# Feed-forward first layer: weight tiles of one half, 512 columns wide, and four gate then four up products

## The chip, the cores and the metric

One Trainium2 chip, all eight cores. Each core computes one half of the sequence of one of four samples; the cores do not exchange data. The metric is the device time of the slowest core in microseconds, the median over runs.

## The reference, cut to what matters

```python
x = x + g1 * (y[:, CTX_LEN:] @ w_out[layer])
x = x + g2 * swiglu(modulate(rms_norm(x, norm_ffn_g[layer]), sh2, sc2),
                    w_ffn_in[layer], w_ffn_out[layer])
return rms_norm(x, final_g)

def swiglu(h, w_in, w_out):
    gate, up = jnp.split(h @ w_in, 2, axis=-1)
    return (jax.nn.silu(gate) * up) @ w_out
```

D_MODEL is 1024 and D_FF is 2816, so `w_ffn_in` has 5632 columns: 2816 of gate, then 2816 of up. Ahead of this stands the mixer (gated DeltaNet and retention), whose output is `y`. Each core has 2048 rows in the feed-forward part.

## The kernel before, in words

The program is written by hand for each engine: TensorE (PE), ScalarE (ACT), VectorE (DVE), GpSimd (POOL) and SyncE (SP) each run a fixed list of instructions, and semaphores order them against each other. An engine that waits holds up everything behind that wait on the same engine. `Engine` (its lines 89, 107, 110, 113, 122, 128, 129, 132 and 147 stand in the profile as the line of every instruction) puts each wait on the instruction that follows it.

**The feed-forward part** works on four groups of 512 rows, each of four blocks of 128 rows. For one group it computes `hT` times `w_fi` in 22 slices of 128 columns of the hidden dimension. A slice j has a gate product and an up product, each of eight 128x128x512 matmuls into one PSUM bank: gate j into bank 4 + j % 2, up j into bank 6 + j % 2. ACT takes the Silu of the gate bank into `sg[j % 3]`, and DVE multiplies the up bank by it into `aT[j]`. PE may write gate j only when Silu j - 2 is done (`f_sg`), and up j only when multiplication j - 2 is done (`f_aT`), since each half has two banks. Then the down product: for each of four blocks, two halves of 22 matmuls with `wfo` (`w_fo` times g2), to which DVE adds the residual (`x2`), ACT takes the sum of squares, and DVE writes `ob`, which SP stores.

**Between the slices** of group g stands the work that makes the input of group g + 1: per block `pe_outproj` (16 matmuls, the mixer's output projection), `dve_x1` (residual), `act_norm` (sum of squares, Ln, Exp: other activation tables than Silu), `dve_xn` (scale), `pe_normT` (eight transposes), `act_h2T` and `dve_h2T` (modulate into `yT`). In the trace PE's rows bank<-yT,hT are the gate and up products, bank<-hT,yT and bank<-rwk,yT the output projection, bank<-idb,hT the transposes and bank<-wfo the down product.

**The first-layer weights** come over POOL's queue, q0, which casts them from float32 in HBM to bfloat16 in one of three buffers `wst` (pieces of `hT`). A tile t holds 256 columns of gate and 256 of up, for two slices; it is loaded by two DMAs of 1024 pieces each (256 columns, 1 KB in HBM, 512 B in SBUF). All 22 slices of a group are 11 tiles, and each group loads them again. Tile t + 3 is issued when PE is done with tile t. The first three tiles are issued by `pool_outs`, inside the loop of the retention's outputs, in its steps 2, 4 and 6 of the second pass; in that loop POOL also computes `q01`, `qtok`, `kd` and `ry` (in the trace q<-kqT, qtok<-rts, kd<-kown, vring<-of), which PE waits for.

**The second-layer weights** are made once, in group 0: SP loads 22 tiles of `w_fo` (512 KB, float32) over its own queue, q1, into two buffers `ob`, and DVE multiplies each by `g2row` into `wfo`. Load j is issued when multiplication j - 2 is done. DVE does one of them behind each of the 22 slices. All queues share the same 16 DMA engines.

Of the kernel before, what the change touches and what calls it, by code (L numbers as in the profile page):

```python
# [7 lines left out]
BF16 = mybir.dt.bfloat16  # L8
# [10 lines left out]
DFF = 2816  # L19
# [186 lines left out]
def build():  # L206
# [26 lines left out]
    with top:  # L233
# [127 lines left out]
        wst = [hT[:, :, c:c + 512].rearrange("p k (h x) -> p k h x", h=2) for c in (1792, 1280, 768)]  # L361
# [9 lines left out]
        sg = [SB(top, "sg%d" % i, [128, 512], BF16) for i in range(3)]  # L371
# [101 lines left out]
        def post_done(x):  # L473

            return tok if pb[x][0] == "v" else ss_ok

# [804 lines left out]

        def pe_ffn(pe):
# [4 lines left out]
            for grp in range(4):  # L1287
                pe.wait_ge(*f_ha.at(grp * 4 + 3))
                pe.wait_ge(*f_hd.at(grp * 4 + 3))
                for j in range(22):  # L1290
                    t = grp * 11 + j // 2
                    if j % 2 == 0:
                        pe.wait_ge(*d_wst[t % 3].at(t))
                    if j >= 2:
                        pe.wait_ge(*f_sg.at(grp, j - 2))
                    elif grp >= 1:
                        pe.wait_ge(*f_sg.at(grp - 1, 20 + j))
                    for k in range(8):
                        m = pe.matmul(banks[4 + j % 2][:, :], wst[t % 3][:, k, 0, (j % 2) * 128:(j % 2 + 1) * 128], yT[:, k, (3 - grp) * 512:(4 - grp) * 512], k == 0, k == 7)
                    m.then_inc(*ffg.up((grp, j)))  # L1300
                    if j >= 2:
                        pe.wait_ge(*f_aT.at(grp, j - 2))
                    elif grp >= 1:
                        pe.wait_ge(*f_aT.at(grp - 1, 20 + j))
                    for k in range(8):
                        m = pe.matmul(banks[6 + j % 2][:, :], wst[t % 3][:, k, 1, (j % 2) * 128:(j % 2 + 1) * 128], yT[:, k, (3 - grp) * 512:(4 - grp) * 512], k == 0, k == 7)
                    m.then_inc(*ffu.up((grp, j), ("wst", t)))
                    if grp < 3 and j in (2, 6, 10, 14):
                        pe_outproj(pe, grp * 4 + 4 + (j - 2) // 4)
                    if grp < 3 and j in (6, 10, 14, 18):  # L1310
                        pe_normT(pe, grp * 4 + 4 + (j - 6) // 4)
# [438 lines left out]
        def act_ffn(act):  # L1750
# [4 lines left out]
            for grp in range(4):  # L1755
                for j in range(22):
                    act.wait_ge(*ffg.at(grp, j))
                    act.activation(sg[j % 3][:], banks[4 + j % 2][:, :], AF.Silu).then_inc(*f_sg.up((grp, j)))
                    if grp < 3 and j in (4, 8, 12, 16):
                        act_norm(act, grp * 4 + 4 + (j - 4) // 4)  # L1760
# [954 lines left out]
```

## Time and profile before

| | |
|---|---|
| median of 3 runs | 1720.45 us (1720.04 to 1720.99) |
| the profiled execution | 1732.41 us |
| span of its slowest core, core 6 | 1730.9 us |
| spans of the eight cores | 1705.3 to 1730.9 us |
| granted TensorE clock, by core | 0.948 to 0.972 |
| PE busy over the span | 1562.8 us, 90% |
| DVE, ACT, POOL busy | 1005.1, 784.6, 614.0 us |
| DMA data, HBM read | 136.67 MB, 181.65 MB |
| feed-forward part on core 6 (first gate product to last down product) | 1207.1 to 1724.1 us |

A share of busy time is a mean over stages with different limits. The mixer, up to about 1207 us, and group 0 of the feed-forward part differ from the groups behind it. The stretches to look at are the retention's output loop (1112 to 1180 us), group 0 (1207 to 1351 us) and the starts of the groups behind it. Spans are those of one execution, whose device time is 1.5 us above the span of its slowest core.

### The profile page before, as it was taken

How to read it: one execution, taken by the hardware profiler on the slowest of the kernel's cores; microseconds unless marked ns; L12 is line 12 of the kernel's file. 1: busy time of each engine (PE TensorE's matmuls, PEld its weight loads, DVE VectorE, ACT ScalarE, POOL GpSimd, SP SyncE). 2: the span in 40 equal slices, each digit the busy share in tenths (PEclk: the TensorE clock that was granted, in tenths of full speed). 3: DMA queues.
4: the chain of work that ended last, by engine and by line, in shares of the span. 5: the costliest groups of instructions: out<-in, count | busy, mean ns of one | idle time of the engine just before them, and what ended most of it. 6: DMA issues, size and time to landing. Idle time of an engine off the chain costs nothing. (4 is left out here: it accounts for less than half of the span.)

```text
span 1730.9 us, 35485 instructions; the slowest of 8 cores (1705.3 to 1730.9 us)
## 1 busy us (share of the span) xinstructions
PE 1562.8 (90%) x14019; PEld 992.3 (57%) x14174; DVE 1005.1 (58%) x2568; ACT 784.6 (45%) x2199; POOL 614.0 (35%) x843
## 2 busy tenths in 40 slices
PE   6698899999999998998979989876989999999998
PEld 1465576667666766556658767763434444444443
DVE  0584678987898789756844683795443232232222
ACT  0563456665666566443542471375331352351211
POOL 1131554454445444323335666672210121121110
PEclk9799999999999998999978878998999999999999
DMA  9861001000100000336320211334999787796791
GB/s 269 248 151 13 8 8 14 8 2 8 14 8 2 2 9 26 98 102 152 92 29 1 26 25 42 106 50 98 193 202 177 122 114 129 122 115 104 108 112 49
DMA packets 155685, 136.67 MB, mean 79 GB/s; under 512 B 22272, under 2 KB 138624, under 8 KB 155520
## 3 DMA queue, kind: packets, MB, share of 16 engines
q0 software_dynamic: 117808, 55.68, 27.2%
q1 hardware_dynamic: 37712, 78.70, 13.9%
q8 instruction: 114, 1.87, 0.4%
q14 instruction: 51, 0.42, 0.1%
HBM read 181.65 MB, written 8.39 MB: 110 GB/s over the span
## 5 line engine op out<-in xcount | busy, mean ns | idle before, releaser
L138 DVE CAST_PREDICATED yT<-lm,bank 128x256 bf16<-128x256 uint8 (+1 forms) x728 | 281.1, 408 | 118.4 <-PE bank L107 116.4
L107 PE MATMUL bank<-yT,hT 128*128 128x512 bf16 x1379 | 308.3, 381 | 10.4 <-DMA hT<-w_fi 6.8
L107 PEld LDWEIGHTS bank<-yT,hT 128*128 128x128 bf16 x1408 | 137.6, 98 | 175.0 <-issue 14.5
L147 POOL DMA_DIRECT2D hT<-w_fi x88 | 77.9, 890 | 403.2 <-PE bank L107 403.2
L107 PE MATMUL bank<-hT,wqk 128*128 128x512 bf16 (+2 forms) x670 | 184.7, 366 | 3.0 <-DVE kT L132 0.8
L107 PEld LDWEIGHTS bank<-yT,Xs 128*128 128x128 bf16 x1248 | 106.2, 98 | 101.7 <-ACT Xs L116 58.0
L116 ACT CAST Xs<-bank 128x128 bf16<-128x128 f32 x624 | 143.6, 271 | 43.9 <-PE bank L107 39.3
L107 PE MATMUL bank<-yT,Xs 128*128 128x64 bf16 x1248 | 146.3, 195 | 14.0 <-ACT Xs L116 12.9
L113 ACT ACTIVATE sg<-bank 128x512 bf16<-128x512 f32 x88 | 52.6, 598 | 221.9 <-PE bank L107 221.7
L107 PE MATMUL bank<-rwk,hT 128*128 128x256 bf16 x1088 | 144.9, 300 | 5.6 <-DVE rts L122 5.6
L122 DVE TENSOR_TENSOR hT<-bank,sg 128x512 bf16<-128x512 f32 x64 | 44.2, 691 | 173.8 <-PE bank L107 146.8
L107 PE MATMUL bank<-yT,Mn 128*128 128x64 bf16 x1248 | 126.5, 196 | 12.8 <-DVE yT L138 4.2
L107 PEld LDWEIGHTS bank<-rwk,hT 128*128 128x128 bf16 x1088 | 115.3, 107 | 27.1 <-DVE rts L122 5.7
L116 ACT CAST yT<-bank 128x256 bf16<-128x256 f32 (+2 forms) x188 | 86.4, 460 | 90.0 <-PE bank L107 88.2
L107 PE MATMUL bank<-Xs,yT 128*128 128x64 bf16 x1040 | 123.9, 194 | 0.0
L107 PE MATMUL bank<-wfo,hT 128*128 128x512 bf16 x502 | 115.0, 379 | 0.5
L107 PEld LDWEIGHTS bank<-yT,Mn 128*128 128x128 bf16 x1248 | 82.5, 99 | 50.5 <-DVE yT L138 32.1
L122 DVE TENSOR_TENSOR rts<-bank,cs_sb 128x256 f32<-128x256 f32 x200 | 70.6, 415 | 64.2 <-PE bank L107 61.3
L122 POOL TENSOR_TENSOR Ks<-ktg,neG 128x256 bf16<-128x256 bf16 x104 | 63.7, 612 | 108.1 <-DVE ktg L119 103.4
L107 PE MATMUL bank<-yT,g 128*128 128x512 bf16 (+2 forms) x361 | 94.9, 380 | 3.8 <-DVE zs L132 2.3
L113 ACT ACT_TABLE_LOAD x72 | 92.4, 1283 | 7.5 <-PE bank L107 5.3
L107 PEld LDWEIGHTS bank<-Xs,yT 128*128 128x128 bf16 x1040 | 80.5, 99 | 24.9
(249 smaller groups left out, 3378.1 us busy)
## 6 DMA issues: line engine op xcount, KB each, us to landing
hT<-w_fi POOLq DMA_DIRECT2D x88, 512.0 KB, 8.5
xt<-xs SPq DMA_DIRECT2D x34, 512.0 KB, 9.4
ob<-w_fo SPq DMA_DIRECT2D x22, 512.0 KB, 7.9
hT<-ada_w SPq DMA_DIRECT2D x8, 1024.0 KB, 16.5
kT<-ada_w SPq DMA_DIRECT2D x8, 1024.0 KB, 6.2
vtok<-ada_w SPq DMA_DIRECT2D x8, 1024.0 KB, 6.3
out<-ob SPq DMA_DIRECT2D x16, 512.0 KB, 2.8
wqk<-w_in POOLq DMA_DIRECT2D x16, 256.0 KB, 6.0
```

The source lines that it names most:

```text
L107: return self.carry(self.real.matmul(out, lhsT, rhs, start=start, stop=stop)) if self.real else Nothing()
L113: return self.carry(self.real.activation(out, in_, func, **kw)) if self.real else Nothing()
L116: return self.carry(self.real.copy(out, in_)) if self.real else Nothing()
L122: return self.carry(self.real.tensor_tensor(out, a, b, op)) if self.real else Nothing()
L138: return self.carry(self.real.copy_predicated(out, mask, data)) if self.real else Nothing()
L147: return self.real.dma_start(out=out, in_=in_)
```

## The change

Tiles of `wst` now hold 512 columns of one half: gate columns of four slices (even t) or up columns of four slices (odd t). A group has six blocks of slices (four slices, the last two), so 12 tiles, of which the last two hold 256 columns. One DMA loads a tile: 1024 pieces of 512 columns (2 KB in HBM, 1 KB in SBUF), or of 256 columns in the last block. PE computes the four gate products of a block, then the transposes and the output projection of the next group's blocks, then the four up products. ACT does four Silus, then `act_h2T` and `act_norm`; `sg` has six buffers. DVE does its four multiplications after the modulation and the residual, and in group 0 two multiplications of `w_fo` ahead of them and one behind each of the first two. Nothing else differs.

```diff
-        wst = [hT[:, :, c:c + 512].rearrange("p k (h x) -> p k h x", h=2) for c in (1792, 1280, 768)]
+        wst = [hT[:, :, c:c + 512] for c in (1792, 1280, 768)]
...
-        sg = [SB(top, "sg%d" % i, [128, 512], BF16) for i in range(3)]
+        sg = [SB(top, "sg%d" % i, [128, 512], BF16) for i in range(6)]
...
+        fblocks = [range(j, min(j + 4, 22)) for j in range(0, 22, 4)]
...
+        def pe_ffgate(pe, grp, b, js):
+            t = grp * 12 + 2 * b
+            pe.wait_ge(*d_wst[t % 3].at(t))
+            for j in js:
+                if j >= 2:
+                    pe.wait_ge(*f_sg.at(grp, j - 2))
+                elif grp >= 1:
+                    pe.wait_ge(*f_sg.at(grp - 1, 20 + j))
+                for k in range(8):
+                    m = pe.matmul(banks[4 + j % 2][:, :], wst[t % 3][:, k, j % 4 * 128:(j % 4 + 1) * 128], yT[:, k, (3 - grp) * 512:(4 - grp) * 512], k == 0, k == 7)
+                m.then_inc(*ffg.up((grp, j), ("wst", t)))
...
+                for b, js in enumerate(fblocks):
+                    pe_ffgate(pe, grp, b, js)
+                    if grp < 3 and 1 <= b <= 4:
+                        pe_normT(pe, grp * 4 + 3 + b)
+                    if grp < 3 and b < 4:
+                        pe_outproj(pe, grp * 4 + 4 + b)
+                    pe_ffup(pe, grp, b, js)
...
+                for b, js in enumerate(fblocks):
+                    for j in js:
+                        act.wait_ge(*ffg.at(grp, j))
+                        act.activation(sg[j % 6][:], banks[4 + j % 2][:, :], AF.Silu).then_inc(*f_sg.up((grp, j)))
+                    if grp < 3 and 1 <= b <= 4:
+                        act_h2T(act, grp * 4 + 3 + b)
+                    if grp < 3 and b < 4:
+                        act_norm(act, grp * 4 + 4 + b)
...
+        def dve_wfo(dve, j):
+            dve.wait_ge(*d_ob[j % 2].at("wfo", j))
+            dve.tensor_tensor(wfo[:, j, :], ob[j % 2][:], g2row[:], ALU.mult).then_inc(*wfo_ok.up(j))
...
+                    half = len(js) // 2
                     if grp == 0:
+                        for j in js[:half]:
+                            dve_wfo(dve, j)
+                    if grp < 3 and 1 <= b <= 4:
+                        dve_h2T(dve, grp * 4 + 3 + b)
+                    if grp < 3 and b < 4:
+                        dve_x1(dve, grp * 4 + 4 + b)
+                    for n, j in enumerate(js):
+                        dve.wait_ge(*f_sg.at(grp, j))
+                        dve.wait_ge(*ffu.at(grp, j))
+                        dve.tensor_tensor(aT[j], banks[6 + j % 2][:, :], sg[j % 6][:], ALU.mult).then_inc(*f_aT.up((grp, j)))
+                        if grp == 0 and n < half:
+                            dve_wfo(dve, js[half + n])
+                    if grp < 3 and b < 4:
+                        dve_xn(dve, grp * 4 + 4 + b)
...
-            for t in range(3, 44):
-                pool.wait_ge(*ffu.at("wst", t - 3))
+            for t in range(3, 48):
+                pool.wait_ge(*(ffu if t % 2 == 0 else ffg).at("wst", t - 3))
                 pool_wst(pool, t)
 
         def pool_wst(pool, t):
-            for half in range(2):
-                c = half * DFF + (t % 11) * 256
-                pool.dma_start(wst[t % 3][:, :, half, :], wfiv[:, :, c:c + 256]).then_inc(*d_wst[t % 3].dma(t))
+            b, half = t % 12 // 2, t % 2
+            js = fblocks[b]
+            c = half * DFF + js[0] * 128
+            pool.dma_start(wst[t % 3][:, :, 0:len(js) * 128], wfiv[:, :, c:c + len(js) * 128]).then_inc(*d_wst[t % 3].dma(t))
```

`pe_ffup` is `pe_ffgate` with tile `grp * 12 + 2 * b + 1`, banks 6 and 7, `f_aT` in the place of `f_sg` and `ffu` in the place of `ffg`.

PE at the start of group 0, before: 48 matmuls are six products, x64 is eight, and four rows of bank<-hT,yT and bank<-rwk,yT are one output projection.

```order
L107 MATMUL bank<-yT,hT 128x512 x48
L107 MATMUL bank<-hT,yT 128x512 x4
L107 MATMUL bank<-rwk,yT 128x512 x4
L107 MATMUL bank<-hT,yT 128x512 x4
L107 MATMUL bank<-rwk,yT 128x512 x4
L107 MATMUL bank<-yT,hT 128x512 x64
L107 MATMUL bank<-hT,yT 128x512 x4
L107 MATMUL bank<-rwk,yT 128x512 x4
L107 MATMUL bank<-hT,yT 128x512 x4
L107 MATMUL bank<-rwk,yT 128x512 x4
L110 MATMUL bank<-idb,hT 128x128 x8
```

The same place after the change:

```order
L107 MATMUL bank<-yT,hT 128x512 x32
L107 MATMUL bank<-hT,yT 128x512 x4
L107 MATMUL bank<-rwk,yT 128x512 x4
L107 MATMUL bank<-hT,yT 128x512 x4
L107 MATMUL bank<-rwk,yT 128x512 x4
L107 MATMUL bank<-yT,hT 128x512 x64
L110 MATMUL bank<-idb,hT 128x128 x8
L107 MATMUL bank<-hT,yT 128x512 x4
L107 MATMUL bank<-rwk,yT 128x512 x4
L107 MATMUL bank<-hT,yT 128x512 x4
L107 MATMUL bank<-rwk,yT 128x512 x4
```

The first output projection now stands behind four products and not six, and the transposes stand ahead of the projection of their block.

DVE at the start of group 0, before: hT<-bank,sg is the multiplication of a slice, wfo<-ob,g that of a tile of `w_fo`, x1b<-bank,x1b the residual.

```order
L122 TENSOR_TENSOR hT<-bank,sg 128x512
L122 TENSOR_TENSOR wfo<-ob,g 128x1024
L122 TENSOR_TENSOR hT<-bank,sg 128x512
L122 TENSOR_TENSOR wfo<-ob,g 128x1024
L122 TENSOR_TENSOR hT<-bank,sg 128x512
L122 TENSOR_TENSOR wfo<-ob,g 128x1024
L122 TENSOR_TENSOR hT<-bank,sg 128x512
L122 TENSOR_TENSOR wfo<-ob,g 128x1024
L122 TENSOR_TENSOR x1b<-bank,x1b 128x512 x2
```

The same place after the change:

```order
L122 TENSOR_TENSOR wfo<-ob,g 128x1024 x2
L122 TENSOR_TENSOR x1b<-bank,x1b 128x512 x2
L122 TENSOR_TENSOR hT<-bank,sg 128x512
L122 TENSOR_TENSOR wfo<-ob,g 128x1024
L122 TENSOR_TENSOR hT<-bank,sg 128x512
L122 TENSOR_TENSOR wfo<-ob,g 128x1024
L122 TENSOR_TENSOR hT<-bank,sg 128x512 x2
L128 TENSOR_SCALAR hT<-x1b,fss 128x8x128
L122 TENSOR_TENSOR wfo<-ob,g 128x1024 x2
```

Two tiles of `w_fo` now come ahead of the first multiplication of a block of slices, and one behind each of the first two; the last two follow each other.

POOL in the retention's output loop, at the first tile of `w_fi`, before (x2 is the two DMAs of one tile):

```order
L122 TENSOR_TENSOR kd<-kown,kds 128x512
L122 TENSOR_TENSOR vring<-of,rzs 128x512
L147 DMA hT<-w_fi 128x8x256 x2
L122 TENSOR_TENSOR q<-kqT,arow 128x512 x2
L122 TENSOR_TENSOR qtok<-rts 128x4x64 x2
```

The same place after the change:

```order
L122 TENSOR_TENSOR kd<-kown,kds 128x512
L122 TENSOR_TENSOR vring<-of,rzs 128x512
L147 DMA hT<-w_fi 128x8x512
L122 TENSOR_TENSOR q<-kqT,arow 128x512 x2
L122 TENSOR_TENSOR qtok<-rts 128x4x64 x2
```

One DMA is issued where two were, ahead of the same work.

## Rows read from the trace of the kernel before

**Rows 1.** The page of the profiled execution, its first line.

```profile
span 1730.9 us, 35485 instructions; the slowest of 8 cores (1705.3 to 1730.9 us)
```

**Rows 2.** Waits of PE, 1200 to 1731 us: us in total, times, longest.

```profile
PE bank L107 <- DMA hT<-w_fi: 6.8, 4, 4.6
```

**Rows 3.** PE in order of time: start, us, operation, [idle before, releaser].

```profile
1274.74 5.12 PE L107 MATMUL bank<-yT,hT 128*128 128x512 bf16 x15 [4.60 <-DMA hT<-w_fi]
...
1299.18 0.61 PE L110 MATMUL bank<-idb,hT 128*128 128x128 bf16 x8 [1.61 <-DVE hT L128]
...
1317.37 0.38 PE L107 MATMUL bank<-wfo,aTb 128*128 128x512 bf16 x1 [2.22 <-DVE wfo L122]
...
1350.82 10.52 PE L107 MATMUL bank<-yT,hT 128*128 128x512 bf16 x47
1361.18 1.03 PE L107 MATMUL bank<-hT,yT 128*128 128x512 bf16 x4
...
1364.63 13.98 PE L107 MATMUL bank<-yT,hT 128*128 128x512 bf16 x63
...
1382.34 2.97 PE L107 MATMUL bank<-yT,hT 128*128 128x512 bf16 x13
...
1480.38 5.99 PE L107 MATMUL bank<-yT,hT 128*128 128x512 bf16 x26
```

**Rows 4.** The chain of waits: start us, us, what.

```profile
1207.14 11.94 PE bank L107 x49
...
1219.13 10.74 PE bank L107 x49
...
1287.86 1.23 DVE wfo L122
...
1315.99 1.24 DVE wfo L122
```

**Rows 5.** DMA from 1275 to 1316 us: packets, MB, share; median us to landing.

```profile
q0 software_dynamic: 8260, 4.16, 88.7%
q1 hardware_dynamic: 1119, 4.06, 30.7%
...
ob<-w_fo SPq DMA_DIRECT2D x7, 512.0 KB, 8.0
```

**Rows 6.** DMA from 1480 to 1580 us, the GpSimd queue.

```profile
q0 software_dynamic: 22386, 11.29, 90.1%
```

**Rows 7.** DMA from 857.5 to 867 us, the GpSimd queue (long pieces).

```profile
q0 software_dynamic: 288, 1.11, 65.8%
```

**Rows 8.** DMA from 120 to 170 us, the GpSimd queue (short pieces).

```profile
q0 software_dynamic: 2080, 0.52, 12.6%
```

**Rows 9.** DMA issues from 1100 to 1200 us: KB each, median us to landing.

```profile
hT<-xo SPq DMA_DIRECT2D x4, 512.0 KB, 3.3
```

**Rows 10.** POOL in order of time, last output loop of the retention.

```profile
1150.06 1.16 POOL L122 TENSOR_TENSOR vring<-of,rzs 128x512 bf16<-128x512 f32 x1 [1.92 <-DVE of L129]
1151.17 1.82 POOL L147 DMA_DIRECT2D hT<-w_fi  x2
...
1159.36 1.16 POOL L122 TENSOR_TENSOR vring<-of,rzs 128x512 bf16<-128x512 f32 x1 [1.73 <-DVE of L129]
...
1167.04 1.16 POOL L122 TENSOR_TENSOR vring<-of,rzs 128x512 bf16<-128x512 f32 x1 [1.92 <-DVE of L129]
```

**Rows 11.** PE in order of time in the same loop.

```profile
1155.54 0.27 PE L107 MATMUL bank<-vown,qkm 128*128 128x128 bf16 x1 [2.77 <-POOL q L122]
```

**Rows 12.** Descriptor writing on POOL, 128-column weight loads: ns min/median/max.

```profile
L147 POOL DMA_DIRECT2D wqk<-w_in x16: 876/937/963, 33.5 to 614.7; - x16
```

**Rows 13.** ACT in order of time where the second group starts.

```profile
1353.44 1.28 ACT L113 ACT_TABLE_LOAD   x1
1354.73 0.60 ACT L113 ACTIVATE sg<-bank 128x512 bf16<-128x512 f32 x1
```

**Rows 14.** Instructions on the tile sg: ns min/median/max, first and last start.

```profile
L122 DVE TENSOR_TENSOR hT<-bank,sg x64: 676/692/693, 1211.8 to 1665.4; 128x512 bf16<-128x512 f32 x64
```

More of the change, by code:

```diff
@@ L1280, in pe_normT, with pe_ffup @@
             m.then_inc(*f_tr.up(blk))
+        def pe_ffgate(pe, grp, b, js):
[9 more added lines that the diff above has]
+                m.then_inc(*ffg.up((grp, j), ("wst", t)))
+        def pe_ffup(pe, grp, b, js):
+            t = grp * 12 + 2 * b + 1
+            pe.wait_ge(*d_wst[t % 3].at(t))
+            for j in js:
+                if j >= 2:
+                    pe.wait_ge(*f_aT.at(grp, j - 2))
+                elif grp >= 1:
+                    pe.wait_ge(*f_aT.at(grp - 1, 20 + j))
+                for k in range(8):
+                    m = pe.matmul(banks[6 + j % 2][:, :], wst[t % 3][:, k, j % 4 * 128:(j % 4 + 1) * 128], yT[:, k, (3 - grp) * 512:(4 - grp) * 512], k == 0, k == 7)
+                m.then_inc(*ffu.up((grp, j), ("wst", t)))
         def pe_ffn(pe):
@@ L1289, in pe_ffn @@
                 pe.wait_ge(*f_hd.at(grp * 4 + 3))
[L1290 to L1311, printed above, removed]
+                for b, js in enumerate(fblocks):
[5 more added lines that the diff above has]
+                    pe_ffup(pe, grp, b, js)
                 if grp < 3:
@@ L1755, in act_ffn @@
             for grp in range(4):
[L1756 to L1760, printed above, removed]
-                    if grp < 3 and j in (7, 11, 15, 19):
-                        act_h2T(act, grp * 4 + 4 + (j - 7) // 4)
+                for b, js in enumerate(fblocks):
+                    for j in js:
+                        act.wait_ge(*ffg.at(grp, j))
[4 more added lines that the diff above has]
+                        act_norm(act, grp * 4 + 4 + b)
                 for bb in range(4):
@@ L2310, in dve_ffn @@
             for grp in range(4):
[L2311 to L2314 removed]
+                for b, js in enumerate(fblocks):
+                    half = len(js) // 2
                     if grp == 0:
[L2316 to L2323 removed]
+                        for j in js[:half]:
[12 more added lines that the diff above has]
+                        dve_xn(dve, grp * 4 + 4 + b)
                 for bb in range(4):
```

12 lines of the change are left out of this document (removed).

## The prediction

> **What bounds the kernel now.** I read the spans first: the profiled execution took 1732.4 us, with a span of 1730.9 us on its slowest core [rows 1]. I then took the stretch that the change touches and asked which wait ends last. From the second group on, PE runs gate, up and down products without a gap: group 1 lasts from 1350.82 to 1480.38, 129.6 us [rows 3]. Group 0 has the same matmuls and lasts from 1207.14 to 1350.82, 143.7 us [rows 3, 4], so it loses 14.1 us. The parts: 6.8 us of waiting for tiles of w_fi in four places [rows 2]; the 15 matmuls behind the longest of these take 5.12 us where 15 at the usual pace take about 3.3, 1.8 us [rows 3]; the first 49 matmuls take 11.94 us where the next take 10.74, 1.2 us [rows 4]; 2.2 us for the last tile of wfo, 1.6 us for a scaled block that DVE delivers late [rows 3]; 0.5 us unassigned. Two flows run together there, the tiles of w_fi on q0 and of w_fo on q1; in group 0 the DMA engines are the bound, elsewhere PE. One more stretch counts: the retention's output loop, where PE waits 2.77 us for POOL's q, just in the step in which POOL writes the descriptors of a w_fi tile [rows 11].
>
> **Part 1, POOL issues one DMA for two.** In the loop POOL is in the circle PE, ACT, DVE, POOL, PE. The step with a tile's two DMAs lasts 9.30 us (1150.06 to 1159.36), the next 7.68 us (1159.36 to 1167.04) [rows 10]: 1.82 us of issuing cost 1.62 us, nearly all in the open. Does one DMA of twice the bytes cost as much as two? A load of 128 columns, with 1024 pieces like these, takes 0.937 us [rows 12] at half the bytes, and here one of two takes 0.91; so the cost goes by pieces, and a tile costs 0.91. The bounds are 0.91 and 1.82 us. Half of 1.62, three times: **-2.4 us** (0 if it went by bytes). Everything up to the feed-forward part comes earlier by this.
>
> **Part 2, the tiles of w_fi.** The price of a piece from q0's shares: 12.6% of 50 us on 16 engines over 2080 pieces is 48 ns at 256 B in SBUF [rows 8]; 90.1% of 100 us over 22386 is 64.4 ns at 512 B [rows 6]; 65.8% of 9.5 us over 288 is 347 ns at 3.9 KB [rows 7]. A 1 KB piece has no row. Carrying on the line of the first two gives 97 ns, between the last two 108 ns, against 129 ns for two old pieces: a tile takes 0.75 to 0.84 of the time. In group 0 a q0 piece takes 70.4 ns (88.7% of 41 us over 8260) and a load on q1 of 512 KB 1.6 us [rows 5]. While PE does eight products, an output projection and the transposes, 17.7 us (1364.63 to 1382.34) [rows 3], the DMA engines have two tiles of 9.0 us, four loads of w_fo and one residual block, 26.2 us; the two shares sum to 1.19 [rows 5], so 22.0 us: 4.3 us behind per block of slices. Over some 4.5 blocks that is 19 us, of which 8.6 us came through to PE (the waits and the slow restart), so the lead of the three buffers is worth about 10 us. After: 13.6 to 15.1 plus 8.2, over 1.19, is 18.3 to 19.6 us, 0.6 to 1.9 behind, at most 8 us in all. That is inside the lead. I put **1.0 us** of remaining waits where 8.6 were (bounds 0 and 8.6).
>
> The Trainium skill speaks against this part: "DMA: Bandwidth & Descriptors", section Specifications, gives 512 B as the least transfer for line rate, which the old pieces already have. The trace does not agree on this queue: 512 B in 64.4 ns is 8 B/ns, 3.9 KB in 347 ns is 11 B/ns [rows 6, 7].
>
> **Part 3, the chain of w_fo.** Each of the two ob buffers goes round: load, multiplication by DVE, next load. Landing is 8.0 us by the median here [rows 5], the multiplication 1.23 us; three turns from 1287.86 to 1315.99 took 9.4 us each [rows 4]. I take 9.3. Before, DVE takes a tile behind every slice. Now the turns are tied to the block: one on top, one behind the first multiplication, so a block lasts at least two turns, 18.6 us. When the second tile is late, DVE stands at it; queued behind is its second multiplication, and PE's fourth up product waits for that bank. PE's block is 17.7 us; block 4 has no output projection (3.45 us, 1361.18 to 1364.63 [rows 3]) and is 14.3 us. Block 1 is covered: DVE multiplies the first two tiles before the first slice, some 6 us earlier. Blocks 2 and 3 stall 0.9 each, block 4 stalls 4.3: **6.1 us**. It replaces the 2.2 and 1.6 us. In the last block the down product reaches tile 21 only after 11 us, enough for a turn.
>
> Group 0 then loses 0.5 + 1.2 + 1.0 + 6.1 = 8.8 us for 14.1: **-5.3 us**.
>
> **Part 4, the starts of groups 1 to 3.** The third gate product waits for the first Silu. So far two up products lie between, and it begins 6.9 us into the group. Now it would begin after two products, 3.45 us in, at 1354.27. ACT has just normed the last output: its table load begins at 1353.44, the first Silu at 1354.73, ends 1355.33 [rows 13]. None of that hangs on the gate product, so PE waits 1.06 us, and the later gates are fine. Three starts: **+3.2 us**.
>
> **Part 5, edits at nothing.** Within a phase of four, a bank is needed again 1.73 us after its product ends, not 3.45. Silu takes 0.60 us [rows 13] and starts under 0.2 us after the product: 0.9 us are left. A DVE multiplication of 0.69 us [rows 14] leaves as much. act_norm holds two table loads of 1.28 us [rows 13], one pass over 1024 columns and small ones; I estimate 5 us, twice the loads. It lies beside four up products and two gates, 10.4 us; the modulation lies beside the projection. Without that cover norm would cost up to 5 us per block. PE's matmuls, in number and size, don't change.
>
> **Sum.** -2.4 - 5.3 + 3.2 = -4.5 us. For the profiled execution 1732.4 becomes 1727.9; the median of the runs shown lies 12 us lower at 1720.45, and the same terms give **1716.0 us**, its own range 1713 to 1719.5.
>
> **Rivals.** *A, w_fo lands sooner.* A load of 512 KB with q0 idle lands in 3.3 us [rows 9], with q0 busy in 8.0: 4.7 us come from sharing. If that shrinks with q0's work (13.6 + 8.2 for 26.2), landing is 7.2 us, a turn 8.5; only block 4 stalls, 2.7 us, and no tile of w_fi is late: group 0 loses 4.4, -9.7 + 3.2 - 2.4 = -8.9, **1711.6 us**. For it: q0 idles at times. Against: q0 is still busy most of a block.
>
> *B, w_fo lands later, the other side.* The engines alternate between the queues by pieces; those of q0 grow from 70 to some 110 ns, and what a load of w_fo stands behind grows. If all 4.7 us grew as 110 to 70, landing would be 10.7 us, a turn 12.1, and blocks 2 to 4 would stall 22.9: 1731.7 us, the far end. At 9.7 us (turn 11.1) they stall 16.9 us: group 0 +4.5, in all +5.3, **1725.8 us**. Place: DVE at its third tile of a block, and PE's fourth up product. The point: from a landing of 8.7 us the change gains nothing, from about 9.3 it is slower by over 0.2%. Against: w_fi is no longer always behind. The skill (same page, Queues, rings and completion order) says that an engine alternates between queues by packet and drains one whole; longer packets then speak for B, and no row shows the packet's size.
>
> *C, the rate of w_fi goes by bytes.* Then 8.6 us of waiting stay, blocks 2 and 3 are hidden in them, block 4 still stalls: 0.5 + 1.2 + 8.6 + 4.3 = 14.6, +0.5 + 3.2 - 2.4 = +1.3, **1721.8 us**. The rule quoted above would give this. The 48, 64.4 and 347 ns speak against it.
>
> *D, the banks come free too late.* If the way over ACT or DVE is 0.1 us too long in each of 44 phases of four: +4.4 to -4.5, about 1720.4; at 0.2 us 1724.8. Only the 0.9 us above would have to be wrong.
>
> **The numbers.** Forecast 0.36, A 0.26, B 0.19, C 0.14, D 0.05. The likeliest is 1716.0. The range that leaves out 2 in 10: from 1709.5 (A, with landing a little under 7 us) to 1726 (B at 9.7 us); beyond lie B's far end and A's. 0.2%, 3.4 us, is about what a measurement can tell from no change. Faster than 1717.0: A and two thirds of the forecast's own, 0.50. Within: the rest of it, C, a little of B and D, 0.29. Slower than 1723.9: 0.21.
>
> **What would show it.** The loop step with a tile of w_fi lasts 8.5 us, and PE's wait for q there is under 2.5 us. In group 0 w_fi waits of PE sum to 1 us or less. PE waits for DVE before the fourth up product of blocks 2 to 4, the longest in block 4, about 4 us. PE waits 1.0 us at the third gate product of groups 1 to 3, for ACT. Group 0 lasts 138 to 139 us, groups 1 and 2 130.6. q0 pieces of 1 KB take 97 to 108 ns by the shares. Wrong would be: a landing of w_fo above 8.7 us; waits on banks in every block of groups 1 to 3; a POOL issue of 1.8 us.

## The result and the profile after

The kernel with the change takes 1715.42 us (median of 6 runs) where the kernel before, run beside it, takes 1720.82 us: a ratio of 0.9967 (95% interval 0.9956 to 0.9979). By the ratio that is 5.7 us less, with 3.6 to 7.6 us as the interval. Both were timed again later: 1717.22 us, ratio 0.9964 (0.9949 to 0.9979), and the kernel before, as one of the kernels under test, 1.0008 (0.9998 to 1.0018). The forecast was 1716.0 us. In some executions the cores of one die run at a lower granted clock and take longer (one of the six, 1843.43 us, has four cores at 0.85 to 0.87); the ratios, and the means over the cores' spans given below, leave such executions out, the medians do not.

The page of the changed kernel: its span, the descriptor writing for the tiles of w_fi, the GpSimd queue over the whole kernel and the landing of both weight flows.

```profile
span 1712.8 us, 35450 instructions; the slowest of 8 cores (1703.2 to 1712.8 us)
...
q0 software_dynamic: 76208, 55.68, 24.6%
...
L147 POOL DMA_DIRECT2D hT<-w_fi x48 | 46.2, 963 | 436.0 <-PE bank L107 436.0
...
hT<-w_fi POOLq DMA_DIRECT2D x40, 1024.0 KB, 10.9
...
ob<-w_fo SPq DMA_DIRECT2D x22, 512.0 KB, 8.3
```

The same 55.68 MB arrive in 76208 pieces, where before there were 117808; 963 ns is the mean of one write of descriptors. The slowest core is now core 4, and the profiled execution took 1714.45 us. The slowest core differs from execution to execution and the eight spans lie 10 us apart (in the profiled execution of before 26 us, as its cores 6 and 7, at a granted clock of 0.95, began group 0 16 and 21 us behind the mean of the others), so below I compare lengths of stages, not ends.

The output loop of the retention, POOL in order of time on core 4, to be laid beside [rows 10], and PE's wait for q, beside [rows 11].

```profile
1135.42 1.16 POOL L122 TENSOR_TENSOR vring<-of,rzs 128x512 bf16<-128x512 f32 x1 [1.93 <-DVE of L129]
1136.52 0.94 POOL L147 DMA_DIRECT2D hT<-w_fi  x1
...
1144.25 1.15 POOL L122 TENSOR_TENSOR vring<-of,rzs 128x512 bf16<-128x512 f32 x1 [2.13 <-DVE of L129]
...
1151.93 1.16 POOL L122 TENSOR_TENSOR vring<-of,rzs 128x512 bf16<-128x512 f32 x1 [1.92 <-DVE of L129]
```

```profile
1140.02 0.22 PE L107 MATMUL bank<-vown,qkm 128*128 128x128 bf16 x1 [1.89 <-POOL q L122]
```

One write of 1 MB costs 0.94 us where two of 512 KB cost 1.82. The step with a tile lasts 8.83 us (1135.42 to 1144.25) where it lasted 9.30; the wait for q is 1.89 us where it was 2.77. The three steps with a tile went from 10.27, 9.30 and 8.30 us to 9.80, 8.83 and 7.62.

PE on core 4 from 1190 us: first the sum of its waits (us in total, times, longest), then the rows at which they stand, which answer to [rows 2, 3].

```profile
PE bank L107 <- DMA hT<-w_fi: 3.9, 2, 3.2
PE bank L107 <- ACT sg L113: 2.9, 3, 1.0
...
PE bank L107 <- DVE hT L122: 1.4, 1, 1.4
```

```profile
1191.35 8.06 PE L107 MATMUL bank<-yT,hT 128*128 128x512 bf16 x31 [2.13 <-DVE yT L129]
...
1262.82 1.90 PE L107 MATMUL bank<-yT,hT 128*128 128x512 bf16 x8 [1.43 <-DVE hT L122]
1265.39 7.07 PE L107 MATMUL bank<-yT,hT 128*128 128x512 bf16 x31 [0.68 <-DMA hT<-w_fi]
...
1276.12 15.44 PE L107 MATMUL bank<-yT,hT 128*128 128x512 bf16 x63 [3.22 <-DMA hT<-w_fi]
...
1329.39 3.62 PE L107 MATMUL bank<-yT,hT 128*128 128x512 bf16 x16
1333.96 3.63 PE L107 MATMUL bank<-yT,hT 128*128 128x512 bf16 x16 [0.95 <-ACT sg L113]
...
1460.07 3.62 PE L107 MATMUL bank<-yT,hT 128*128 128x512 bf16 x15
1464.64 3.63 PE L107 MATMUL bank<-yT,hT 128*128 128x512 bf16 x16 [0.95 <-ACT sg L113]
```

Group 0 lasts from 1191.35 to 1329.39, 138.0 us, and group 1 to 1460.07, 130.7 us. In group 0 one wait for DVE stands at 1262.82, at the fourth up product of block 3, and two for w_fi stand around block 4; the 63 matmuls behind the long one take 15.44 us where 63 take 13.98 [rows 3], 1.5 us of slow restart. At the start of groups 1 and 2 (and 3, not shown) PE stands 0.95 us for ACT, at the third gate product.

ACT on core 4 at that place, beside [rows 13]: the norm of the last output ends, the table load begins at 1332.01, the first Silu at 1333.30.

```profile
1331.55 0.44 ACT L113 ACTIVATE oss<-oss 128x1 f32<-128x1 f32 x2
1332.01 1.28 ACT L113 ACT_TABLE_LOAD   x1
1333.30 1.08 ACT L113 ACTIVATE sg<-bank 128x512 bf16<-128x512 f32 x2
```

The DMA of 60 us in group 0 (packets, MB, share of 16 engines; median us to landing), first the kernel before on its core 6, then the changed one on core 4, over the same numbers of the clock.

```profile
q0 software_dynamic: 11023, 5.56, 78.9%
q1 hardware_dynamic: 1761, 6.43, 32.3%
...
ob<-w_fo SPq DMA_DIRECT2D x12, 512.0 KB, 7.9
```

```profile
q0 software_dynamic: 6710, 6.44, 78.4%
q1 hardware_dynamic: 1744, 6.36, 30.9%
...
ob<-w_fo SPq DMA_DIRECT2D x11, 512.0 KB, 8.5
```

At the same share q0 moves 6.44 MB where it moved 5.56: 117 us of engine time per MB for 136, 14% less. The two windows do not lie at the same place of group 0, which core 6 began at 1207.14 and core 4 at 1191.35. I therefore also took 24 to 84 us behind the first gate product on each of the eight cores: in the mean the share of q0 falls from 85.7% to 78.2%, its data rise from 6.0 to 6.5 MB, a MB takes 116 us for 137, and the sum of the two shares falls from 1.18 to 1.09. A piece of before takes 78.9% x 60 x 16 / 11023 = 68.7 ns. After, 6710 pieces of 960 B in the mean are some 5870 of 1 KB and 840 of 512 B; with 68.7 ns for the short ones, a long one takes 118 ns, against 137 for two. The DMA engines are still full: in both kernels the shares of the two queues sum to 1.09 or more. Beside PE-bound groups, from 1460 to 1560 us, the GpSimd queue of the changed kernel shows this:

```profile
q0 software_dynamic: 10886, 9.94, 71.0%
```

There a piece of 1 KB takes 115 ns by the same working (with 64.4 ns for the short ones [rows 6]), against 129 for two, 11% less.

DVE on core 4 in group 0: the multiplications of w_fo and what queues behind them.

```profile
1252.05 1.23 DVE L122 TENSOR_TENSOR wfo<-ob,g 128x1024 bf16<-128x1024 f32 x1 [4.71 <-DMA ob<-w_fo]
1254.23 1.22 DVE L122 TENSOR_TENSOR wfo<-ob,g 128x1024 bf16<-128x1024 f32 x1 [0.95 <-DMA ob<-w_fo]
...
1260.93 1.22 DVE L122 TENSOR_TENSOR wfo<-ob,g 128x1024 bf16<-128x1024 f32 x1 [2.27 <-DMA ob<-w_fo]
1262.07 0.68 DVE L122 TENSOR_TENSOR hT<-bank,sg 128x512 bf16<-128x512 f32 x1
1264.12 1.22 DVE L122 TENSOR_TENSOR wfo<-ob,g 128x1024 bf16<-128x1024 f32 x1 [1.36 <-DMA ob<-w_fo]
...
1270.75 1.22 DVE L122 TENSOR_TENSOR wfo<-ob,g 128x1024 bf16<-128x1024 f32 x1 [3.55 <-DMA ob<-w_fo]
1274.13 1.22 DVE L122 TENSOR_TENSOR wfo<-ob,g 128x1024 bf16<-128x1024 f32 x1 [2.15 <-DMA ob<-w_fo]
```

DVE waits for every tile of w_fo, and the turn of a buffer lasts 8.9 to 10.0 us (1252.05 to 1260.93, 1264.12 to 1274.13). The block's first tile to the next block's first is 18.7 us, two turns. At 1260.93 the order that the prediction described is to be seen: tile first, then the product (1262.07) whose bank PE's fourth up product waits for.

To even out the cores I read the length of each group (first gate product to first gate product; the last one to the last down product) on all eight, and the waits of PE within group 0. Means over eight cores, in us:

| kernel | median, ratio to before (95%) | group 0 (least to most) | groups 1, 2 | last | waits in group 0: w_fi / DVE |
|---|---|---|---|---|---|
| before | 1720.82 | 143.5 (141.0 to 146.9) | 129.56 | 114.45 | 8.1 / 2.0 |
| before, again | 1722.75, 1.0008 (0.9998 to 1.0018) | 144.0 (141.2 to 148.2) | 129.56 | 114.45 | 9.2 / 0.9 |
| the change | 1715.42, 0.9967 (0.9956 to 0.9979) | 138.3 (136.5 to 140.2) | 130.69 | 115.25 | 3.1 / 1.6 |
| the change, again | 1717.22, 0.9964 (0.9949 to 0.9979) | 138.3 (137.3 to 142.7) | 130.69 | 115.25 | 3.0 / 2.0 |
| E1, tiles by two DMAs | 1722.64, 0.9996 (0.9972 to 1.0020) | 142.0 (139.5 to 145.9) | 130.69 | 115.89 | 7.3 / 0.7 |
| E2, mixed first block | 1715.18, 0.9955 (0.9942 to 0.9967) | 137.9 (136.2 to 139.9) | 129.56 | 114.83 | 3.0 / 1.3 |
| E3, tile issued earlier | 1711.86, 0.9946 (0.9933 to 0.9958) | 137.1 (136.0 to 138.1) | 130.69 | 115.25 | 2.0 / 2.4 |
| E4, no loads of w_fo | 1708.59, 0.9926 (0.9911 to 0.9941) | 131.7 (130.5 to 132.5) | 130.69 | 115.25 | 0 / 0 |
| E5, before with E3's edit | 1721.67, 0.9976 (0.9965 to 0.9986) | 147.0 (144.3 to 151.8) | 129.56 | 116.14 | 10.1 / 1.8 |
| E6, E2 and E3 together | 1716.16, 0.9937 (0.9921 to 0.9953) | 139.5 (137.3 to 142.9) | 129.56 | 115.22 | 3.8 / 1.8 |
| E7, half of each w_fi tile in group 0 | 1709.02, 0.9906 (0.9893 to 0.9919) | 131.4 (130.5 to 132.1) | 130.69 | 115.36 | 0 / 0 |
| E8, three buffers for w_fo | 1718.24, 0.9956 (0.9945 to 0.9967) | 139.9 (138.4 to 142.3) | 130.69 | 115.32 | 5.4 / 0 |
| E9, E3 and the last norm deferred | 1711.04, 0.9937 (0.9912 to 0.9962) | 138.0 (135.6 to 142.0) | 129.56 | 114.13 | 2.7 / 1.9 |

Kernels were timed in three calls on three chips (E1 to E4; E5 to E8; E9 and the two repeats), the kernel before at a median of 1722.03, 1726.36 and 1722.04 us in them. Ratios go by the runs of the own call; medians of different calls are not to be subtracted. Lengths of group 0 carry the chip too: the kernel before took 4 us more in the second call than in the others, and E3 and E6, with the same order and pieces in group 0, differ by 2.4 us (137.1 and 139.5).

### The profile page after: what moved, and what is told of

Same layout as the page of the kernel before. It is cut to its first block and busy times, and to the rows that moved or that the text cites. A ratio compares the mean times of both kernels' runs of the same rounds, so it can differ in the third digit from the quotient of the medians.

```text
span 1712.8 us, 35450 instructions; the slowest of 8 cores (1703.2 to 1712.8 us)
## 1 busy us (share of the span) xinstructions
PE 1539.6 (90%) x14019; PEld 977.1 (57%) x14174; DVE 1003.4 (59%) x2568; ACT 784.5 (46%) x2199; POOL 581.6 (34%) x803
## 3 DMA queue, kind: packets, MB, share of 16 engines
q0 software_dynamic: 76208, 55.68, 24.6%
## 5 line engine op out<-in xcount | busy, mean ns | idle before, releaser
L147 POOL DMA_DIRECT2D hT<-w_fi x48 | 46.2, 963 | 436.0 <-PE bank L107 436.0
L116 ACT CAST Xs<-bank 128x128 bf16<-128x128 f32 x624 | 143.5, 271 | 45.7 <-PE bank L107 40.9
L107 PE MATMUL bank<-rwk,hT 128*128 128x256 bf16 x1088 | 131.6, 282 | 5.6 <-DVE rts L122 5.6
L107 PEld LDWEIGHTS bank<-rwk,hT 128*128 128x128 bf16 x1088 | 108.9, 101 | 21.0 <-DVE rts L122 5.7
```

The source lines that it names most:

```text
L107: return self.carry(self.real.matmul(out, lhsT, rhs, start=start, stop=stop)) if self.real else Nothing()
L116: return self.carry(self.real.copy(out, in_)) if self.real else Nothing()
L147: return self.real.dma_start(out=out, in_=in_)
```

## The experiments

**E1. The pieces alone.** The order of the change stays, but each tile of w_fi comes by DMAs of 256 columns, with pieces and count as before.

```diff
-            pool.dma_start(wst[t % 3][:, :, 0:len(js) * 128], wfiv[:, :, c:c + len(js) * 128]).then_inc(*d_wst[t % 3].dma(t))
+            for x in range(0, len(js) * 128, 256):
+                pool.dma_start(wst[t % 3][:, :, x:x + 256], wfiv[:, :, c + x:c + x + 256]).then_inc(*d_wst[t % 3].dma(t))
```

> The changed kernel with one thing undone: each full tile of w_fi is loaded by two DMAs of 256 columns (1 KB in HBM, 512 B in SBUF) and not by one of 512; the order of all products, Silus and multiplications stays as changed. Theory P (the longer pieces make group 0 shorter): group 0, 138.3 us on the mean of the eight cores after the change and 143.5 before, goes back to 142 to 144 us, and with the loop steps back at 9.3 us for a tile the time is 1720 to 1722 us. Rival O (the new order does it: two w_fo tiles ahead of the first slice, other places for the projections): group 0 stays at 138 to 139 us and only the loop's 1.6 us come back, 1717 us.

Measured: 1722.64 us, ratio 0.9996, and nothing is left of the gain. The loop steps are back at 10.27, 9.30 and 8.30 us. Group 0 lasts 142.0 us, with waits for w_fi on its slowest core as in the kernel before (us in total, times, longest; then the two queues from 1215 to 1275 us):

```profile
PE bank L107 <- DMA hT<-w_fi: 9.2, 4, 4.8
```

```profile
q0 software_dynamic: 11497, 5.80, 83.3%
q1 hardware_dynamic: 1728, 6.29, 32.9%
```

A piece takes 69.6 ns, as before. Against E2 and E3 of the same call (137.9 and 137.1 us, whose group 0 is the changed kernel's), the long pieces are worth 4.1 to 4.9 us of group 0. What the new order is worth stays open. The 143.5 and 144.0 us of the kernel before would leave it 1.5 to 2.0, but they come from other chips, and the differences between chips are as large. The last group also waits again: 115.89 us.

**E2. The starts of groups 1 to 3.** PE does two gate and two up products before the other two gates in the first block of these groups, and DVE its first two multiplications ahead of x1.

```diff
-                    pe_ffgate(pe, grp, b, js)
+                    mixed = grp >= 1 and b == 0
+                    pe_ffgate(pe, grp, b, js[:2] if mixed else js)
+                    if mixed:
+                        pe_ffup(pe, grp, b, js[:2])
+                        pe_ffgate(pe, grp, b, js[2:])
...
-                    pe_ffup(pe, grp, b, js)
+                    pe_ffup(pe, grp, b, js[2:] if mixed else js)
...
-                    if grp < 3 and b < 4:
+                    if grp < 3 and b < 4 and not (grp >= 1 and b == 0):
                         dve_x1(dve, grp * 4 + 4 + b)
                     for n, j in enumerate(js):
+                        if 1 <= grp < 3 and b == 0 and n == 2:
+                            dve_x1(dve, grp * 4 + 4 + b)
```

> The changed kernel, but in the first block of groups 1 to 3 PE does gate 0, gate 1, up 0, up 1, gate 2, gate 3, projection, up 2, up 3, and DVE does the first two multiplications ahead of the residual. Theory (the third gate product waits for a Silu that ACT can only start after the norm of the last output): the three waits of 0.95 us for ACT go, groups 1 and 2 last 129.6 us again and not 130.7, the last 114.1 to 114.3, and the time is 3.4 us under the changed kernel, about 1712 us. Rival: the wait only moves to up 2, whose bank needs the first multiplication behind that Silu, or to the second half of the tile, and groups 1 and 2 stay above 130.2 us, 1714 to 1716 us.

Measured: 1715.18 us, ratio 0.9955. That interval overlaps the one of the change, so the gain is read from the stages. PE on its slowest core runs over the start of group 1 without a gap, 48 matmuls in one row:

```profile
1327.35 1.46 PE L107 MATMUL bank<-wfo,aTb 128*128 128x512 bf16 x6
1328.65 10.52 PE L107 MATMUL bank<-yT,hT 128*128 128x512 bf16 x48
```

Groups 1 and 2 are back at 129.56 us, so the wait for ACT was the whole of the added 1.13 us each. The last group is at 114.83 and not at the 114.13 that it takes with no wait (E9): on four of eight cores 1.0 to 1.5 us of waiting for w_fi appear in it, some 22 us after its start, at the first up product of the second block. The cause is probably that gates 2 and 3 come two up products later, so that the first tile's buffer comes free 3.45 us later; the tile that PE waits for is the one loaded into that buffer. This is argued from the order, and not shown by an edit; E9, which leaves PE's order as it is, has no such wait. The waits take 0.7 us of the gain back.

**E3. Where POOL writes the descriptors.** The tile is issued behind POOL's work of the step and ahead of the wait for the scaled rows (xn), where POOL stands idle.

```diff
+                if p and i in (2, 4, 6):
+                    pool.wait_ge(*r_z.at(p, i - 1))
+                    pool_wst(pool, i // 2 - 1)
                 n = i - 2
...
                     pool.tensor_tensor(ry, of[n % 2], rzs[n % 3][:], ALU.mult).then_inc(*r_y.up((p, n)))
-                if p and i in (2, 4, 6):
-                    pool.wait_ge(*r_z.at(p, i - 1))
-                    pool_wst(pool, i // 2 - 1)
```

> The changed kernel, but in the retention's output loop POOL issues the tile of w_fi behind q01, qtok and kd, where it has been idle for 1.9 us waiting for DVE, and not behind ry. Theory (issuing lies in the circle PE, ACT, DVE, POOL): the loop steps with a tile, 9.80, 8.83 and 7.62 us, go to 8.7, 7.7 and 7.0 us, 2.5 to 3 us in all, about 1712.5 us. Rival (a step with a tile is longer because the tile's data moves, or because of where DVE and PE are by then): the steps stay within 0.2 us and so does the time.

Measured: 1711.86 us, ratio 0.9946. POOL in the loop on its slowest core, core 2:

```profile
1133.40 0.94 POOL L147 DMA_DIRECT2D hT<-w_fi  x1
1135.38 1.15 POOL L122 TENSOR_TENSOR vring<-of,rzs 128x512 bf16<-128x512 f32 x1 [1.04 <-DVE of L129]
1143.06 1.16 POOL L122 TENSOR_TENSOR vring<-of,rzs 128x512 bf16<-128x512 f32 x1 [1.92 <-DVE of L129]
...
1150.76 1.15 POOL L122 TENSOR_TENSOR vring<-of,rzs 128x512 bf16<-128x512 f32 x1 [1.05 <-DVE of L129]
1157.65 1.15 POOL L122 TENSOR_TENSOR vring<-of,rzs 128x512 bf16<-128x512 f32 x1 [2.12 <-DVE of L129]
```

The idle time in front of vring shrinks from 1.93 to 1.04 us by the 0.94 us of writing, and the steps last 8.65, 7.68 and 6.89 us: 1.15, 1.15 and 0.73 less than with the change, 3.0 us in all. The first two are as long as the steps without a tile behind them, 8.66 and 7.70 us: no part of the issue is in the open there.

**E4. What w_fo costs w_fi.** Of the 22 loads of w_fo only the first two are made, and the multiplications reuse them.

```diff
-            for j in range(2, 22):
-                sp.wait_ge(*wfo_ok.at(j - 2))
-                sp.dma_start(ob[j % 2][:], wfov[:, j, :]).then_inc(*d_ob[j % 2].dma(("wfo", j)))
...
-            dve.wait_ge(*d_ob[j % 2].at("wfo", j))
+            dve.wait_ge(*d_ob[j % 2].at("wfo", j % 2))
```

> The changed kernel without 20 of the 22 loads of w_fo (DVE multiplies the first two tiles again and again, so wfo is wrong and 11.5 MB are not read). Left out: those loads alone. Theory W (group 0 loses its time to the sharing of the DMA engines by w_fi and w_fo, and to the chain of w_fo): PE waits for neither, group 0 lasts 131 to 132 us (129.6 + 1.2 at the slow start + 0.5) for 138.3, the time is 1708 to 1709 us. Rival: the tiles of w_fi are late by themselves, and waits for w_fi of 2 us or more stay; group 0 lasts over 133 us.

Measured: 1708.59 us, group 0 131.7 us, with no wait left in it on any core. From 1215 to 1275 us q0 is at the same share, in stretches with pauses between them, and a tile lands in half the time that it takes beside w_fo (19.3 us on core 4 of the change):

```profile
q0 software_dynamic: 7456, 6.91, 77.5%
...
hT<-w_fi POOLq DMA_DIRECT2D x5, 1024.0 KB, 10.5
```

So the late tiles of w_fi come from the DMA engines' time and not from POOL's. The two chains stop here together, so this run does not say which held PE.

**E5. E3's edit in the kernel before.** The same three lines moved there.

> The kernel before, with only POOL's two DMAs of a w_fi tile moved behind q01, qtok and kd in the retention's output loop. Theory: issuing lies in the loop's circle, so its steps of 10.27, 9.30 and 8.30 us become those of the changed kernel with the same move, 8.65 us, 7.7 us and 6.9 us (two DMAs are 1.82 us, just inside POOL's idle 1.9 us): 4.6 us, 1716 us. Rival (1.82 us do not fit into the idle time once DVE is done earlier): steps of 9.0 to 9.2 and 8.0 to 8.2 us, 1718 us.

Measured: 1721.67 us, ratio 0.9976 (0.9965 to 0.9986). The steps with a tile go from 10.27, 9.30 and 8.30 to 8.40 to 8.64, 7.68 and 6.88 us; the two steps between them grow by 0.13, and the five together lose 4.5 to 4.8 us. 0.24% of 1726.36 is 4.1 us. Group 0 took 147.0 us here and the last group 116.14, more than in any other run, with no profile of the unedited kernel on this chip beside them. But the mean over the eight cores' spans is 4.8 us below that of the kernel before in the same call (1714.4 and 1719.2 us), as much as the loop gained. And the kernel before has a mean of 1714.1 to 1714.9 us in the other two calls, 4 to 5 us less than here. So the long groups belong, by this reckoning, to the chip, and next to nothing was given back.

**E6. E2 and E3 together.**

> The changed kernel with both edits that were run apart: gate and up products mixed in the first block of groups 1 to 3, and POOL's tile issued behind q01, qtok and kd. If the two gains add up: groups 1 and 2 at 129.6 us, loop steps of 8.65, 7.7 and 6.9 us, 6 us under the changed kernel, 1709 to 1710 us. If the mixed order costs in group 3, where three of eight cores waited 1.0 to 1.5 us for a tile of w_fi, 1710.5 to 1711.5 us.

Measured: 1716.16 us, ratio 0.9937 (0.9921 to 0.9953). Both gains are there: steps of 8.65, 7.67 and 6.88 us, groups 1 and 2 of 129.56 us. So is the price of the mixed block, up to 2.8 us of w_fi waits on one core in the last group, which lasts 115.22 us. E3 alone has 0.9946 in its call; the two intervals overlap.

**E7. Less of w_fi, or a shorter wait for w_fo?** Of group 0's twelve tiles those that are loaded while it runs, 3 to 11, are loaded by half.

```diff
-            pool.dma_start(wst[t % 3][:, :, 0:len(js) * 128], wfiv[:, :, c:c + len(js) * 128]).then_inc(*d_wst[t % 3].dma(t))
+            ks = slice(0, 4 if 3 <= t < 12 else 8)
+            pool.dma_start(wst[t % 3][:, ks, 0:len(js) * 128], wfiv[:, ks, c:c + len(js) * 128]).then_inc(*d_wst[t % 3].dma(t))
```

> The changed kernel, but in group 0 each tile of w_fi behind the first three is loaded only in its first four of eight slices of the model dimension (half the pieces, same piece size; the rest of the buffer is stale). Left out: half the bytes of nine tiles. Theory chain (the turns of the two ob buffers bound a block of slices): w_fi is never late, yet PE still waits for DVE in up products of group 0, most in block 4, 2 us or more in all, and group 0 lasts 133.5 to 135 us. Rival, bandwidth (all of the loss is the sharing of the engines): no waits, 131 to 132 us as without the loads of w_fo.

Measured: 1709.02 us, group 0 131.4 us, no wait for w_fi nor for DVE. From 1215 to 1275 us:

```profile
q0 software_dynamic: 3730, 3.40, 40.4%
q1 hardware_dynamic: 2016, 7.34, 35.7%
...
ob<-w_fo SPq DMA_DIRECT2D x14, 512.0 KB, 5.4
```

With q0 at half its share w_fo lands in 5.4 us for 8.5 (means over the eight cores: 5.1 for 8.2), and its chain no longer reaches PE. A limit by the buffers' turns alone, whatever q0 does, is excluded; a limit by turns that q0 makes long is not, and E8 was made for that.

**E8. A third buffer for w_fo.** In the changed kernel, ob has three buffers in place of two for the loads of w_fo.

```diff
-            for j in range(2, 22):
-                sp.wait_ge(*wfo_ok.at(j - 2))
-                sp.dma_start(ob[j % 2][:], wfov[:, j, :]).then_inc(*d_ob[j % 2].dma(("wfo", j)))
+            for j in range(3, 22):
+                sp.wait_ge(*wfo_ok.at(j - 3))
+                sp.dma_start(ob[j % 3][:], wfov[:, j, :]).then_inc(*d_ob[j % 3].dma(("wfo", j)))
...
```

> The changed kernel with three buffers ob for the tiles of w_fo in the place of two. Theory chain: a tile of w_fo is never waited for by DVE, PE's waits for DVE in group 0 (1 to 4 us a core) go, and group 0 lasts 135.5 to 136.5 us for 138.3, 1713 us. Rival, bandwidth: what w_fo gains w_fi loses, PE's waits for w_fi grow from 3 to 5 us or more, group 0 stays at 138 us or over and the time at 1715.

Measured: 1718.24 us. The waits of PE on its slowest core within group 0, and the landing of w_fo there:

```profile
PE bank L107 <- DMA hT<-w_fi: 4.2, 3, 2.5
```

```profile
ob<-w_fo SPq DMA_DIRECT2D x13, 512.0 KB, 8.7
```

The waits for DVE are gone on all cores, 0 where E6 (same call, same group 0) has 1.8 us, and the waits for w_fi are 5.4 us where E6 has 3.8. The sums are 5.4 and 5.5 us, the groups 139.9 and 139.5. What the third buffer frees, w_fi pays: group 0 is bound by the time of the DMA engines, and the turns of ob only decide which of the two flows PE waits for.

**E9. The last norm behind the first two Silus.** On top of E3, ACT norms the last output of groups 0 to 2 after the first two Silus of the next group. PE's order stays that of the change.

```diff
                         act.activation(sg[j % 6][:], banks[4 + j % 2][:, :], AF.Silu).then_inc(*f_sg.up((grp, j)))
+                        if grp and j == 1:
+                            act_onorm(act, grp * 4 - 1)
...
-                for bb in range(4):
...
+                for bb in range(4 if grp == 3 else 3):
+                    act_onorm(act, grp * 4 + bb)
```

> The changed kernel with POOL's tile issued behind q01, qtok and kd, and on ACT the norm of the last output of groups 0 to 2 put behind the first two Silus of the next group; PE's order stays as changed. Theory (the waits at the starts of groups 1 to 3 come from ACT's order alone): they go without the cost that the mixed order had, waits for w_fi in group 3, so groups 1 and 2 last 129.6 us, group 3 114.1 us on all cores, 3.4 us under the run with POOL's edit alone: 1708 to 1709 us. Rival: the norm, now later, holds up DVE's last output and by it the residual or the first multiplication of the group, and a wait of PE for DVE takes its place: groups at 130 us or more.

Measured: 1711.04 us, ratio 0.9937 (0.9912 to 0.9962). ACT at the start of group 1, on its slowest core:

```profile
1327.30 0.60 ACT L113 ACTIVATE sg<-bank 128x512 bf16<-128x512 f32 x1 [7.52 <-PE bank L107]
1329.03 0.60 ACT L113 ACTIVATE sg<-bank 128x512 bf16<-128x512 f32 x1 [1.13 <-PE bank L107]
1329.52 1.05 ACT L113 ACTIVATE g<-hT 128x1024 bf16<-128x1024 f32 x1
...
1332.42 1.28 ACT L113 ACT_TABLE_LOAD   x1
1333.72 1.08 ACT L113 ACTIVATE sg<-bank 128x512 bf16<-128x512 f32 x2
```

The first Silu is now released by PE itself, with the table loaded before the 7.52 us of idle time in front of it. The norm lies beside the third and fourth gate products, and the third Silu comes late without stopping PE, whose up products need other banks. Groups 1 and 2 last 129.56 us and the last 114.13 us on all eight cores: the 3.4 us are won without E2's price. It beats the kernel before. Its interval overlaps that of the changed kernel in the same call (0.9964), but the mean over the eight cores' spans is 5.9 us lower (1703.8 and 1709.7 us), near the sum of E3's 3.0 and the 3.4 of the starts.

**E10 and E11. The two kernels again.**

> The changed kernel again, to see how well group 0 repeats from call to call and beside the kernel before on one chip: group 0 138 to 139.5 us on the mean of the cores, time 1715 to 1716 us or 0.9965 of the kernel before.

> The kernel before again, for its group 0 beside that of the changed kernel on one chip. Theory P (the pieces make most of the gain, the order little): 142 to 144 us, so close to the 142.0 of the changed kernel with split tiles. If it is 145 us or more, as with POOL's edit alone (147.0), the order has a share of its own of 3 us or more.

Measured: 0.9964 and 1.0008. Group 0 lasts 138.3 and 144.0 us, within 0.6 us of the first profiles; its difference, 5.7 us, agrees with the first, 5.2 us. Groups 1 and 2 and the last group agree to 0.01 us.

## Why the prediction was right, and where it was not

| term | forecast | measured |
|---|---|---|
| loop of the retention | -2.4 | -1.6 |
| group 0 | -5.3 | -5.2 (again: -5.7) |
| starts of groups 1 to 3 | +3.2 | +3.1 |
| sum | -4.5 | -3.7 (ratio: -3.6 to -7.6) |

**Part 1, mis-sized.** The price of a write goes by pieces, as the prediction took it: 0.94 us for the forecast 0.91, at twice the bytes. The step that was off is "Half of 1.62, three times". The two halves of the 1.82 us are not worth the same: the first 0.88 us less of writing shortened the steps by 0.47, 0.47 and 0.68 us. E3 has the remainder: the last 0.94 us of writing cost 1.15, 1.15 and 0.73 us. The idle time that POOL had before each vring could have hidden all of it, had the write stood there. The step with a tile is 8.83 us where 8.5 was forecast; the wait for q, 1.89 us, is under the 2.5 that were named.

**Part 2, mis-sized twice.** The direction is shown by E1. The slow restart before was 1.5 us and not 1.8: the row of 15 matmuls [rows 3] stands for two products, 16 matmuls, and two products elsewhere have a row of 3.62 us (1329.39 above), not 3.3. A 1 KB piece takes 115 ns outside group 0, not 97 to 108, and 118 ns in it: a tile takes 0.86 to 0.89 of the time, not 0.75 to 0.84. Carrying on from the 256 B and 512 B rows gave too low a figure, and so did the line to the 3.9 KB row; by bytes, the GpSimd queue goes from 8.0 to 8.9 B/ns. The Trainium skill ("DMA: Bandwidth & Descriptors", section Specifications) gives 512 B as enough for line rate, by which the long pieces would have gained nothing; the runs do not agree: in one call group 0 lasts 137.1 and 137.9 us with them and 142.0 with the short ones. The remaining waits for w_fi are 3.1 us by the mean, not 1.0. With 0.86 the prediction's own working gives 15.5 + 8.2 over 1.19, 19.9 us, 2.2 behind per block and 10 us over 4.5 blocks, the whole of the lead of 10 us. The 1.19 was off too: the shares of the changed kernel sum to 1.09, and then it is 21.7 us, 4.0 behind per block, 18 us in all and 8 beyond the lead, where waits of 4.8 us and a restart of 1.5 were measured. "That is inside the lead" was the step that failed.

**Part 3, right in its chain, wrong in its price.** Turns of 9.3 us were forecast with a landing of 8.0; on core 4 they last 8.9 to 10.0 with 8.5, and a block lasts two of them. DVE stands at the tile and PE's fourth up product waits behind it, as described, at 1262.82. But the stalls sum to 1.6 us (again: 2.0) and not 6.1. By place, as means over the sixteen traces of cores of the changed kernel (both runs), they are 0.2 us in block 2, 1.0 in block 3, 0.3 in block 4 and 0.3 in the last block, for 0.9, 0.9, 4.3 and nothing. In block 4, where 4.3 us were forecast, PE was already standing for w_fi (3.22 us at 1276.12, where DVE stands for its tile as well, until 1274.13). It stands so, for 1.1 to 3.3 us, at the first up product of block 4 in all sixteen, 2.4 us of the 3.1. The prediction added two waits that lie at the same time, and it counted w_fi's as nearly nothing.

**Why group 0 still came out at -5.3.** Forecast were 1.0 and 6.1, 7.1 us of waits; measured 3.1 and 1.6, 4.8 us, and the slow restart behind the long wait (1.5 us on core 4), which the forecast did not have. E8 shows why the exchange hardly matters: take one wait away and the other takes its place. E4 and E7 show the size of it: with either flow thinned, group 0 lasts 131.4 to 131.7 us, so all the contention is worth 6.7 us now and was worth about 12 before. The sum was near by two errors of opposite sign, not by knowledge of the parts.

**Part 4, right.** The wait was forecast at 1.06 us and is 0.95; each group is 1.13 us longer, the last by 0.8, since before it had 0.3 us of waits for w_fi that are gone. E2 and E9 each take the wait away and give back the 129.56 us.

**Part 5, right.** Within groups 1 to 3 PE waits for no bank but at the starts, and norm and modulation cost nothing.

**The rivals.** *A* (w_fo sooner) did not come, and *B* (w_fo later) came to next to nothing. The 7.9 and 8.5 us above are those of one core each. The medians of the eight cores, from 1215 to 1275 us, are 7.9 to 8.2 us before and 8.0 to 8.5 after, 8.1 and 8.2 in the mean, and E1, with short pieces, has 8.1. The working of *B*, by which the landing grows as the piece does, is not borne out: the piece grew from some 69 to some 118 ns. The Trainium skill ("DMA: Bandwidth & Descriptors", section Queues, rings and completion order) has an engine drain one packet whole before it turns to the other queue; how the engines take turns here, by packet or by single piece as *B* had it, no run shows. *C* (by bytes) is partly right: of the 16 to 25% that the long pieces were to save, 11 to 15% came. *D* (banks too late) did not come.

**Where the rest of the gain lies.** The terms sum to -3.7 us, and with the second pair of runs to -4.2; the ratios say -5.7 and -6.2. The time is that of the slowest core, and the terms are means over cores. In the call of the second pair the mean over the eight cores' spans is 4.5 us lower with the change (1714.2 and 1709.7 us), which the terms nearly give. The slowest core lies 6.4 us above that mean before and 4.8 after, so some 1.6 us come from cores that lie closer together. The cores differ in the length of group 0 and in when they begin it; which of the two narrowed is not shown.

**What stays open.** How the gain of group 0 divides between pieces and order: the pieces have 4.1 to 4.9 us by E1, the order what is left. The start of group 0 does not help: in the mean over the cores it lies at 1187.1 and 1188.4 us with the change and at 1190.9 and 1189.4 without, but the 1190.9 holds the two late cores, and the other six have 1186.3.

## What to carry to other kernels

Where two flows share full DMA engines, count their engine time against PE's and look for one loss: here the waits of the single chains traded places, and the buffer added to one was paid by the other. A price carried over to a new piece size needs a run of its own before a lead of a few us is built on it. And a write of descriptors cost nothing here where its engine stood idle for another one, and up to 1.2 times its own length in front of the work that others wait for: ask for its place in the order before its number.

## What the runs showed that was not expected

- One write of 1024 pieces takes 0.94 us on POOL at 1 MB, and took 0.91 at 512 KB. In front of q it costs 0.73 to 1.15 us of the loop's step; behind kd, where POOL waits for DVE, nothing.
- q0's price for a piece in SBUF: 48 ns at 256 B, 64.4 to 71 at 512 B, 115 to 118 at 1 KB, 347 at 3.9 KB. Doubling 512 B saves 11% alone and 14 to 15% under contention.
- A load of 512 KB on q1 lands, by the medians of single cores, in 3.3 us with q0 idle, in 4.7 to 5.8 us with q0 at 40 to 43%, and in 7.7 to 8.7 us with q0 at 73 to 89%.
- Group 0, the one stretch bound by the DMA engines, varies by 6 to 7 us among the cores of one execution of the kernel before, where groups 1 and 2 agree to 0.01 us. Even the mean over all cores moved by 2.4 us from one chip to another: differences of 1 or 2 us there need both kernels traced on one chip.
